# The experts' down slices move from SyncE's queue to a queue of GpSimd

## What was changed

SyncE keeps the gate/up loads alone. The 22 down loads of an expert are issued by GpSimd from its own queue, with the same rings and the same waits on the two splits. The request for the next expert's token rows stands behind the thirteenth down load of an expert, and the gather ahead of the last expert stands before that expert's first down load.

```diff
@@ -2811,25 +2811,11 @@
                         sp.dma_start(GRAW[:, r, u * D:(u + 1) * D].rearrange("p (k f) -> p k f", k=DT),
                                      wt(e, ahead)[:, f * P:(f + 1) * P].rearrange("(k p) f -> p k f", p=P)).then_inc(g_loaded[r].sem, 16)
 
-                def load_d(w, e, n):
-                    half, f = divmod(n, FU)
-                    for c in (d_hi, d_lo):
-                        wait(sp, w, c, DU, before(n, DU, DRING))
-                    sp.dma_start(draw[n % DRING], down_w(e)[f * P:(f + 1) * P, half * HALF:(half + 1) * HALF]).then_inc(d_loaded[n % DRING].sem, 16)
-
                 def body(w, e, after, ahead):
-                    for n in range(DLEAD):
-                        load_d(w, e, n)
-                        if n == 0:
-                            load_g(w, e, FRING)
-                    for f in range(FU):
-                        if 0 < f < FU - FRING:
-                            load_g(w, e, f + FRING)
-                        elif f > 0:
-                            load_g(w, after, NEXT[f - FU + FRING], FU, ahead)
-                        load_d(w, e, f + DLEAD)
-                    for f in range(FU - DLEAD):
-                        load_d(w, e, FU + f + DLEAD)
+                    for f in range(FU - FRING):
+                        load_g(w, e, f + FRING)
+                    for f in NEXT:
+                        load_g(w, after, f, FU, ahead)
 
                 nb = sp.value_load(self.NBI[0:1, 0:1], min_val=1, max_val=NBLK)
                 with sp.Fori(0, nb) as b:
@@ -3006,16 +2992,29 @@
                     pool.sem_inc(asked.sem, 1)
                     fetch()
 
+                def load_d(w, e, n):
+                    half, f = divmod(n, FU)
+                    for c in (d_hi, d_lo):
+                        wait(pool, w, c, DU, before(n, DU, DRING))
+                    pool.sem_inc(asked.sem, 1)
+                    pool.dma_start(draw[n % DRING], down_w(e)[f * P:(f + 1) * P, half * HALF:(half + 1) * HALF]).then_inc(d_loaded[n % DRING].sem, 16)
+
+                def body(w, e):
+                    for n in range(DU):
+                        load_d(w, e, n)
+                        if n == FU + 1:
+                            ask(w)
+
                 pool.wait_ge(idx_ready.sem, idx_ready.base + 2)
                 fetch()
                 find_places()
                 nb = pool.value_load(self.NBI[0:1, 0:1], min_val=1, max_val=NBLK)
                 with pool.Fori(0, nb) as b:
                     with pool.Fori(0, E - 1) as e:
-                        ask(b * E + e)
+                        body(b * E + e, e)
                     with pool.Fori(E - 1, E) as e:
                         first_rows(b, b * E + e)
-                        ask(b * E + e)
+                        body(b * E + e, e)
                     for i in range(2):
                         second_rows(b, i)
                     pool.wait_ge(high_used.sem, high_used.base + b * (2 * TT) + 2 * TT)
```

## What the kernel has to compute

```python
def _swiglu(h, wg, wu, wd):
    return (jax.nn.silu(h @ wg) * (h @ wu)) @ wd

def _moe(h, router, wg, wu, wd):
    ...
    out = jnp.zeros_like(hf)
    for e in range(N_EXPERTS):
        out = out + gates[:, e:e + 1] * _swiglu(hf, wg[e], wu[e], wd[e])
    return out.reshape(b, s, d)
```

## The kernel as it stood

| | before |
|---|---|
| time, median of 2 runs | 3153.41 us (3150.61 to 3156.21) |
| profiled execution, its time and its span | 3153.12 us, 3151.3 us |
| TensorE busy | 2802.2 us (89%) |
| VectorE busy | 1528.8 us (49%) |
| ScalarE busy | 1084.0 us (34%) |
| GpSimd busy | 192.2 us (6%) |
| SyncE's hardware queue | 317.09 MB, 35.1% of 16 engines' span |
| software queue (GpSimd's indirect loads) | 10.09 MB, 1.0% |
| stage of the experts, 1460 to 2020 us | DMA engines 82 to 92% busy, 235 to 264 GB/s |

### Profiler output for the unedited kernel

The page is one execution under the profiler, slowest core; times in us unless marked ns, Lnnn a source line. Parts: engine busy times, 40 slices in busy tenths (PEclk is TensorE's granted clock), DMA queues, the critical chain, the costliest instruction groups (busy, mean ns, idle before and its releaser), DMA issues. The chain is left out here.

```text
span 3151.3 us, 38521 instructions
## 1 busy us (share of the span) xinstructions
PE 2802.2 (89%) x14820; PEld 2402.3 (76%) x14820; DVE 1528.8 (49%) x2056; ACT 1084.0 (34%) x1460; POOL 192.2 (6%) x202
## 2 busy tenths in 40 slices
PE   7999987999979999749999999939999697699997
PEld 6779866878767798649888888838878576588785
DVE  3536645233255366437777777763232426442323
ACT  2334113222133241115555555532222316332221
POOL 0010200000000122021000000200000001000000
PEclk9999888999989998869999999979999895899998
DMA  4310015152132100146888888852240310251521
GB/s 144 97 46 1 1 54 157 47 140 74 37 111 92 43 1 1 64 139 190 231 240 234 240 235 241 250 140 81 82 126 31 94 39 28 60 137 48 141 60 64
DMA packets 435423, 334.21 MB, mean 106 GB/s; under 512 B 23728, under 2 KB 375984, under 8 KB 435168
## 3 DMA queue, kind: packets, MB, share of 16 engines
q1 hardware_dynamic: 429216, 317.09, 35.1%
q0 software_dynamic: 3008, 10.09, 1.0%
q10 hardware_dynamic: 3072, 5.24, 0.4%
HBM read 322.38 MB, written 9.99 MB: 105 GB/s over the span
## 5 line engine op out<-in xcount | busy, mean ns | idle before, releaser
L1833 PE MATMUL psum<-x_split,gate_up_split 128*128 128x512 f32 x1056 | 413.9, 392 | 15.4 <-PEq L2002 7.4
L1834 PE MATMUL psum<-x_split,gate_up_split 128*128 128x512 f32 x1056 | 413.6, 392 | 0.0
L1835 PE MATMUL psum<-x_split,gate_up_split 128*128 128x512 f32 x1056 | 413.1, 391 | 0.0
L2875 PE MATMUL psum<-x_slots_split,gate_up_split 128*128 128x320 f32 x1424 | 384.4, 348 | 15.4 <-DVE gate_up_split L3100 12.7
L2876 PE MATMUL psum<-x_slots_split,gate_up_split 128*128 128x160 f32 x1424 | 317.6, 244 | 0.0
L2131 PE MATMUL psum<-x_split,w_split 128*128 128x512 f32 x1248 | 293.9, 395 | 16.0 <-DVE w_split L2168 6.2
L2131 PE MATMUL psum<-w_split,x_split 128*128 128x512 f32 (+1 forms) x1248 | 282.5, 388 | 22.5 <-DVE w_split L2168 18.9
L1936 DVE TENSOR_TENSOR arena<-arena,psum 128x512 f32<-128x512 f32 x66 | 45.4, 688 | 512.2 <-ACT arena L1891 512.2
L2131 PEld LDWEIGHTS psum<-x_split,w_split 128*128 128x128 f32 x1248 | 234.5, 190 | 75.1 <-issue 20.1
L2131 PEld LDWEIGHTS psum<-w_split,x_split 128*128 128x128 f32 x1248 | 230.9, 192 | 73.8 <-ACT w_split L2148 19.3
L2875 PEld LDWEIGHTS psum<-x_slots_split,gate_up_split 128*128 128x128 f32 x1424 | 265.1, 192 | 22.5 <-issue 20.4
(11 more groups left out here) (452 smaller groups left out, 4307.5 us busy)
## 6 DMA issues: line engine op xcount, KB each, us to landing
arena<-in_moe_w_gate SPq DMA_DIRECT2D x91, 512.0 KB, 4.2
arena<-in_moe_w_up SPq DMA_DIRECT2D x91, 512.0 KB, 5.6
arena<-in_moe_w_down SPq DMA_DIRECT2D x176, 256.0 KB, 5.2
arena<-in_ffn_w_gu SPq DMA_DIRECT2D x88, 512.0 KB, 5.3
arena<-in_ffn_w_down SPq DMA_DIRECT2D x132, 256.0 KB, 3.1
arena<-in_w_in SPq DMA_DIRECT2D x32, 1024.0 KB, 5.4
arena<-in_ffn_w_gate SPq DMA_DIRECT2D x22, 512.0 KB, 4.1
arena<-in_ffn_w_up SPq DMA_DIRECT2D x22, 512.0 KB, 5.7
```

Of the source, the lines that this page charges most:

```text
L1833: nc.tensor.matmul(out, w[0], XR[:, 0, k, :], start=k == 0, stop=False)
L1834: nc.tensor.matmul(out, w[0], XR[:, 1, k, :], start=False, stop=False)
L1835: mm = nc.tensor.matmul(out, w[1], XR[:, 0, k, :], start=False, stop=k == DT - 1)
L2875: hi = lambda start, stop: nc.tensor.matmul(out, wt[0], XE[:, k8, :, :].rearrange("p s n -> p (s n)"), start=start, stop=stop)
```

## On the chip

The edit cost 1.4% of the run time.

The changed kernel took 3192.45 us (median of 2 runs, 3187.04 to 3197.86) against 3153.41 us: a ratio of 1.014, 95% interval 1.0103 to 1.0176. It is 39 us slower. The profiled execution took 3197.86 us, with a span of 3196.2 us.

What follows compares the result with a forecast made beforehand. TensorE was taken to set the pace inside an expert. Late slices cost 23 + 8 + 6 = 37 us, less 1 or 2 saved, giving 3153 + 36 = 3189 us, range 3166 to 3217.

Steps and rivals of the forecast that it cites:

- Nothing to gain from relieving SyncE: Expert starts: TensorE's regular 10.9 us wait is for VectorE's split, not a load; freeing SyncE buys 0 to 3 us.
- The last expert, 23 us: Before the last expert, GpSimd's eight gathers delay the first down slice to about 1997 us; TensorE has no slack: 23 us.
- The first expert, 8 us: Before the first expert, work on the places delays the first slice to near 1430.5 us and the reduction behind it: 8 us.
- Later slices in the closing runs, 6 us: Each expert's down phase: last slices arrive up to 1.5 us later, part of it hidden; 6 us in eight experts.
- The strongest rival, 3153 us: GpSimd's loads land quickly, the down phase loses nothing, earlier gate/up loads remove expert-start waits: about 3153 us; called unlikely.

## Looking back

### Why the prediction was right in its total, and which of its terms were off

The main cause: the down slices were put behind other work in GpSimd's program, and the first slice of an expert heads a chain on which TensorE has next to no slack. Issuing the last expert's first six loads ahead of the eight gathers, and nothing else, took 17.5 of the 39.2 us away; doing the same for the first expert, ahead of the work on the places, took another 9.5 by the medians (5.0 by the length of the stage in the traces). Of the 12.3 us that then remained, 5.4 are GpSimd's drain at the end of the stage, and 4.9 the closing runs of seven experts, into which SyncE, relieved of the down slices, now puts a gate/up load; the last 2 us are the balance of smaller differences, the largest of them in the first expert. The prediction was 3189 us, as 23 + 8 + 6 less one or two; the measured time is 3192.45.

- **Nothing to gain from relieving SyncE: right, but I took it to be free.** I argued that TensorE's regular wait at an expert's start is for VectorE's place in its own order and not for a load. It stayed (10.9 us over seven starts before, 11.5 over eight after). The gate/up loads even take longer from issue to landing, 6.7 us at the median for an up unit where it was 5.6, and one of them now falls into each closing run but the last (below).
- **The last expert, 23 us: mechanism right, size a few us too large.** The reorder gave 17.5 us back; the trace shows the expert beginning 19.5 us late and TensorE waiting 17.8, so the chain had some 2 us of slack where I had said none. I took the end of the gathers, 1990.6 us, from the trace before and the landing from gathers in heavy traffic. After the change the eight gathers took 2004.81 - 1995.03 = 9.8 us, where they had taken 1990.62 - 1977.57 = 13.1, and ScalarE could begin 2009.32 - 2004.81 = 4.5 us after the first slice's issue, where I had used 5.2 to 6.7.
- **The first expert, 8 us: about right.** The reduction came 8.0 us late against the stage's begin, TensorE waited 5.6 us for it, and the reorder gave back 9.5 us by the medians and 5.0 by the stage in the traces. (The intervals of the two kernels overlap, and the reorder also made the work on the places 9 us longer, so the price of this slice is known to a few us only.) I had left out 2.2 us between the end of the places and the first load, in which GpSimd reads the number of passes and enters its loops; a landing faster than I had charged made up for it.
- **Later slices in the closing runs, 6 us: size about right, reason not.** I charged GpSimd's queue with landing every expert's last slices up to 1.5 us later. The runs of the first seven experts did become longer, by 4.7 to 4.9 us together in each of four traces, and in the seventh the last four slices landed in 4.4 to 5.5 us where they had taken 2.8 to 3.4. But the eighth expert's slices, from the same queue, landed in 2.9 to 3.7 us and its run lost nothing. What sets the seven apart is the gate/up unit, two loads of 512 KB, that SyncE now asks for some 4 us into the run, where its old order put it at the end; no gate/up load falls into the eighth's run. A slice there is asked for some 4 to 5 us before it is needed, so a landing of 5 us makes ScalarE wait. No run held that gate/up load back alone; this is read from the traces. That the term came out near 6 is luck in part.
- **The end of the stage: missing.** The prediction had no term for GpSimd's drain, which the next stage waits for: 2.84 us before, 8.24 after, 5.4 us more. The sum came out close by luck: the last expert had been charged about as much too much, 4 to 5 us, as the drain that was left out.
- **The strongest rival, 3153 us, fell** on its condition: TensorE's wait at the expert starts did not go away.

That the queue is not the cause at the last expert was shown the other way round: with all weight loads on SyncE's hardware queue, and the last expert's down loads held until the gathers had landed, the kernel took 18.2 us more than before, with a wait of 15.4 us on TensorE.

The section "Issuing engines are not separate DMA queues" of the Trainium skill's page "DMA: Bandwidth & Descriptors" says that loads started by different engines run on the same 16 DMA engines and interleave, so that a second issuing engine saves only the time of issuing. The traces agree: one queue's load of 256 KB landed in 5.4 us at the median where the other's took 5.2, and the last down slices of GpSimd's queue landed in 4.4 to 5.5 us beside a gate/up load of SyncE's (seventh expert), in 2.9 to 3.7 without one (eighth).

### What to carry to other kernels

Before loads move to another engine's queue, list what stands ahead of them in that engine's program, and look at the first load of each round, whose consumer may have no slack: here two pieces of work of some 10 to 20 us, hidden until then, became 27 of the 39 us lost by the medians. If the move is wanted all the same, issue the first ring of loads ahead of that work. Ask also what the relieved engine will do sooner: its remaining loads move up, and here they fell where the other queue's loads had little time to land. And look at the end of the stage, where an engine with a software queue may be the one that all others wait for.

### What the runs showed of the hardware

Where SyncE's down loads were held on a semaphore that GpSimd raised, the increment, which stood behind eight gathers in GpSimd's program, rose while the third was still under way (1960.59 us, against 1967.2 for the end of the last). A semaphore raised this way does not say that the loads ahead of it have been issued. With the hold on the gathers' own semaphore SyncE's loads began 2.8 us after the last gather was issued. The section "DMA Instruction — SWDGE (GPSIMD)" of the Trainium skill's page "Perfetto Trace Analysis" has the sequencer free for the next instruction once it has pushed such a load to a wait queue; this trace agrees.

GpSimd's drain at the end of the stage took 8.242 us in all four traces of kernels with the down slices on GpSimd, whatever the order of the loads, 2.840 us in the kernel before and in both that only held loads back, and 1.782 us with 88 further small loads. It isn't set by the number of loads alone (34, 122 and 210 loads gave 2.840, 1.782 and 8.242 us), and these runs don't show what does set it.

In the changed kernel a plain load of 256 KB occupied GpSimd for 0.54 us in most cases (0.67 at most), each of the eight gathers ahead of the last expert, of as many bytes, for 0.94 to 1.01.
